# The row of a product-key expert stage in SBUF, copied by VectorE, instead of in PSUM, copied by ScalarE

### What is the reference?

```python
def block_fn(xb):                      # 128 tokens, 1024 features, float32
    qd = (xb @ w_query).reshape(-1, 8, 2, 128)
    ...                                # scores, top 16 of each side, top 16 of the sums
    g = softmax(top_s)
    u = expert_down[idx]               # idx: 8 x 16 experts for each token
    act = gelu(einsum('thkd,td->thk', u, xb))
    return einsum('thk,thkd->td', g * act, expert_up[idx])
```

### Which lines change?

The row h2 gets a buffer of its own in SBUF (128 x 1024 float32). VectorE copies it there from the router's buffer at the start of each tile, after its own dots of the tile before; ScalarE no longer copies it. The dots read it from SBUF. PSUM banks 2 and 3, now unused by the dots, take the router's transposes of h2, which were in banks 4 and 5, and TensorE's wait for the router's scores ahead of them goes.

```diff
     def tensor(self, pe, n):
         g, nc = self.g, self.g.nc
         pe.wait_ge(self.h2_in, n * 16 + 16)
-        if not own:
-            pe.wait_ge(self.s_kept, n * 4)
         for k in range(KD):
-            last = nc.tensor.transpose(g.ps[:, 4 * 512 + k * P:4 * 512 + (k + 1) * P], self.h2[:, k * P:(k + 1) * P],
+            last = nc.tensor.transpose(g.ps[:, 2 * 512 + k * P:2 * 512 + (k + 1) * P], self.h2[:, k * P:(k + 1) * P],
                                        g.ident[:])
...
-        A(self.h2T[:].rearrange("p k r -> p (k r)"), g.ps[:, 4 * 512:6 * 512], ACT.Copy).then_inc(self.h2T_kept, 1)
+        A(self.h2T[:].rearrange("p k r -> p (k r)"), g.ps[:, 2 * 512:4 * 512], ACT.Copy).then_inc(self.h2T_kept, 1)
...
-        idx, gate = sb("idx", [P, SLOTS], U32), sb("gate", [P, SLOTS])
-        h2_ps = g.ps[:, 2 * 512:4 * 512]
+        idx, gate, h2 = sb("idx", [P, SLOTS], U32), sb("gate", [P, SLOTS]), sb("h2", [P, D])
...
         def _(pe):
             pe.sem_inc(summed, RING)
-            drive(rt.tensor(pe, 0, own=True), 99)
+            drive(rt.tensor(pe, 0), 99)
...
         def _(act):
...
                 route = rt.scalar(act, n + 1)
-                if not first:
-                    act.wait_ge(dotted, n * SLOTS)
-                act.wait_ge(rt.h2_in, n * 16 + 16)
-                A(h2_ps, rt.h2[:], ACT.Copy).then_inc(h2_kept, 1)
...
         def _(dve):
...
                 route = rt.vector(dve, n + 1)
+                if not first:
+                    dve.wait_ge(dotted, n * SLOTS)
+                V.tensor_copy(h2[:], rt.h2[:]).then_inc(h2_kept, 1)
                 dve.wait_ge(h2_kept, n + 1)
                 for k in range(SLOTS):
                     dve.wait_ge(landed[k % RING], n * PER + 16 * (k // RING) + 16)
-                    dot(k % RING, h2_ps, dots[:, k:k + 1], dotted)
+                    dot(k % RING, h2[:], dots[:, k:k + 1], dotted)
```

More of the change, by code:

```diff
@@ L1476, in load_constants, with tensor @@
                 sp.dma_start(self.keys[:], self.g.io["sub_keys"]).then_inc(self.keys_in, 16)
-    def tensor(self, pe, n, own=False):
+    def tensor(self, pe, n):
         g, nc = self.g, self.g.nc
         pe.wait_ge(self.h2_in, n * 16 + 16)
-        if not own:
-            pe.wait_ge(self.s_kept, n * 4)
         for k in range(KD):
-            last = nc.tensor.transpose(g.ps[:, 4 * 512 + k * P:4 * 512 + (k + 1) * P], self.h2[:, k * P:(k + 1) * P],
+            last = nc.tensor.transpose(g.ps[:, 2 * 512 + k * P:2 * 512 + (k + 1) * P], self.h2[:, k * P:(k + 1) * P],
                                        g.ident[:])
```

### Where does the old version spend its time?

The page is one execution under the profiler, slowest core; times in us unless marked ns, Lnnn a source line. Parts: engine busy times, 40 slices in busy tenths (PEclk is TensorE's granted clock), DMA queues, the critical chain, the costliest instruction groups (busy, mean ns, idle before and its releaser), DMA issues.

```text
span 4351.4 us, 39676 instructions
## 1 busy us (share of the span) xinstructions
PE 3477.1 (80%) x11633; PEld 1918.4 (44%) x11633; DVE 2340.8 (54%) x4722; ACT 1058.0 (24%) x3027; POOL 1123.2 (26%) x1232
## 2 busy tenths in 40 slices
PE   7699997469997687797787788778779778878875
PEld 1698775135555343352353344334325334434422
DVE  0652111736662767457556646645745755664674
ACT  1110112124432222222222222222222222222222
POOL 0020110400000233333333333333333333333332
PEclk9799998679998898899899899889889989989988
DMA  7233210742223799999999999999999999999996
GB/s 275 70 97 118 81 63 25 255 166 82 87 92 135 308 387 397 372 389 388 371 382 377 372 382 384 375 376 381 368 379 384 393 380 382 386 381 386 406 376 263
DMA packets 210634, 1269.30 MB, mean 292 GB/s; under 512 B 25875, under 2 KB 51099, under 8 KB 74060
## 3 DMA queue, kind: packets, MB, share of 16 engines
q0 software_dynamic: 159504, 1114.68, 65.1%
q1 hardware_dynamic: 50902, 152.03, 10.0%
HBM read 1218.26 MB, written 48.36 MB: 291 GB/s over the span
## 4 chain that ended last, share of the span: by engine, by line
PE 30%; DMA 26%; issue 6%; ACT 4%; DVE 3%; POOL 0%; POOLq 0%; ACTq 0%; DVEq 0%; SPq 0%
PE ps L1774 27%; DMA e_buf<-in_experts,e_idx 25%; PE ps L1504 3%; ACT e_wts L1819 2%; DVE e_buf L1847 2%; ACT e_diag L1823 1%; ACT e_acts L1817 1%; POOL e_buf L1741 0%; DMA e_buf<-in_experts,e_idxT 0%; DMA r_wq<-in_w_query 0%; DVE r_row L1593 0%; DVE r_work L1592 0%; DVE r_work L1589 0%; POOLq L58 0%; PE ps L1792 0%
## 5 line engine op out<-in xcount | busy, mean ns | idle before, releaser
L1774 PE MATMUL ps<-e_buf,e_diag 128*128 128x512 f32 x4096 | 2016.0, 650 | 615.8 <-ACT e_diag L1823 615.1
L1847 DVE SCALAR_TENSOR_TENSOR e_buf<-e_buf,ps 128x1024 f32<-128x1024 f32 x1024 | 1239.3, 1220 | 1095.7 <-DMA e_buf<-in_experts,e_idx 1025.6
L1774 PEld LDWEIGHTS ps<-e_buf,e_diag 128*128 128x128 f32 x4096 | 831.5, 209 | 1730.1 <-issue 980.1
L1741 POOL DMA_INDIRECT e_buf<-in_experts,e_idx x1024 | 974.5, 952 | 1796.1 <-PE ps L1774 1740.5
L1817 ACT ACTIVATE e_acts<-e_dots 128x4 f32<-128x4 f32 x256 | 52.6, 205 | 2044.3 <-DVE e_buf L1847 2044.2
L1823 ACT ACTIVATE e_diag<-ident,e_wts 128x128 f32<-128x128 f32 x1024 | 327.3, 390 | 25.8
L1504 PEld LDWEIGHTS ps<-r_h2T,r_wq 128*128 128x128 f32 x2304 | 269.3, 193 | 34.1 <-issue 34.1
L1504 PE MATMUL ps<-r_h2T,r_wq 128*128 128x128 f32 x2304 | 269.9, 276 | 3.1 <-DMA r_wq<-in_w_query 3.1
L830 PE MATMUL ps<-xo_w_out,xo_catT 128*128 128x512 f32 x512 | 224.6, 592 | 1.7 <-DVE xo_x L863 1.7
L1819 ACT ACTIVATE e_wts<-e_acts,e_gate 128x1 f32<-128x1 f32 x1024 | 218.5, 284 | 8.3
L74 PE MATMUL ps<-p_wth,hT_high 128*128 128x512 f32 (+1 forms) x432 | 170.6, 395 | 10.9 <-PEq L413 10.9
(11 more groups left out here) (338 smaller groups left out, 3007.2 us busy)
## 6 DMA issues: line engine op xcount, KB each, us to landing
w_mod_sb<-in_w_mod SPq DMA_DIRECT2D x12, 2048.0 KB, 8.4
e_buf<-in_experts,e_idx POOLq DMA_INDIRECT x1024, 9.0
p_wt<-in_w_rows SPq DMA_DIRECT2D x6, 2048.0 KB
proj_d<-p_ev POOLq DMA_DIRECT2D x48, 256.0 KB, 2.3
x_zgv<-proj_d SPq DMA_DIRECT2D x8, 1536.0 KB
p_w<-in_w_chan SPq DMA_DIRECT2D x20, 512.0 KB, 4.3
r_wq<-in_w_query SPq DMA_DIRECT2D x4, 2048.0 KB, 20.3
xbc_d<-p_res POOLq DMA_DIRECT2D x12, 516.0 KB, 3.0
```

The source lines that it names most:

```text
L1741: return pool.indirect_dma_start(out=buf[s][:], out_offset=None, in_=io["experts"], in_offset=bass.IndirectOffsetOnAxis(ap=numbers, axis=0 ...
L1774: last = nc.tensor.matmul(g.bank(cols), diag[:, k % RING, :], buf[k % RING][:, D + cols * 512:D + (cols + 1) * 512], start=(k == 0), stop= ...
L1847: V.scalar_tensor_tensor(out=down, in0=down, scalar=1.0, in1=row, op0=ALU.mult, op1=ALU.mult, accum_out=out).then_inc(sem, 1)
```

### What were the times without the change?

| | before |
|---|---|
| time, median of 3 | 4352.86 us (4346.2 to 4353.81) |
| profiled execution: time, span | 4352.86 us, 4351.4 us |
| TensorE busy | 3477.1 us (80%) |
| VectorE busy | 2340.8 us (54%) |
| ScalarE busy | 1058.0 us (24%) |
| GpSimd busy | 1123.2 us (26%) |
| granted TensorE clock, mean | 0.905 |
| gathers through the software queue | 1114.68 MB, 65.1% of 16 DMA engines' span |
| from 2520 to 2880 us | DMA share 0.97, 383 GB/s |

### Faster or slower?

New time over old: 1.0107, so slower.

| | before | after |
|---|---|---|
| time, median of 4 | 4349.53 us | 4391.98 us (4389.1 to 4394.91) |
| ratio | 1 | 1.0107, 95% interval 1.009 to 1.0124 |
| GpSimd busy | 1123.2 us | 1348.0 us |
| VectorE busy | 2340.8 us | 2354.8 us |
| ScalarE busy | 1058.0 us | 1050.6 us |

What follows compares the result with a forecast made beforehand. The expert stage's ring of eight buffers was taken to set the pace; held gather issues add 128 x 0.35 = 45 us, less a small boundary gain, giving 4394 us, range 4340 to 4465 (slower 0.75, same 0.15, faster 0.10).

Steps and rivals of the forecast that it cites:

- The cause: Expert stage: dots with two SBUF operands hold gathers issued beside them, as line 1645 did: 1.49 us instead of 0.94.
- the rows it names: Profile rows of the kernel before, cited for gathers taking 0.94 us beside present dots and 1.49 beside line 1645.
- The size of a hold: Expert stage: dots cover 1.22 of each 2.8 us; near 45% of issues held some 0.8 us, 0.35 on average.
- turns of the ring: Expert stage: eight buffers cycle through gather, dots, weights, sums, next gather; 128 turns over 2850 us, about 22 us each.
- That late issues reach the end of the kernel: Expert stage: one issue in each turn of the eight buffers lies on the path, 128 x 0.35 = 45 us.
- way to the other side: GpSimd's 0.77 us slack between issues absorbs the hold, boundary waits come back in part: 4330 us; faster given 0.10.
- The gain at the tile boundaries: Tile start: VectorE's 56.0 us wait for ScalarE's copy goes, but the fourth dot awaits its data; gain 0 to 10 us.

### Why was the prediction right?

**The cause: right.** It was said that dots with two SBUF operands hold the gathers that GpSimd issues beside them until the dot ends. That is the main cause of the measured slowdown, 42 us between the medians (1.07%, or 46 us, between the means). Putting only the row into SBUF, with the copy still on ScalarE, cost 0.91% (0.69 to 1.12) and raised a gather's issue from 952 to 1167 ns, as the whole change did; moving only the copy to VectorE, into PSUM, left it at 955 ns and cost 0.22% (0.05 to 0.4). The dots' own length, as forecast, hardly moved: 1227 ns against 1220. The Trainium skill states this in "SBUF — State Buffer", section "SBUF: two separate sides": VectorE and GpSimd share a pair of SBUF ports, taken as an exclusive lock for a whole instruction, and a VectorE operation with two SBUF inputs counts against a GpSimd operation that reads SBUF. The trace agrees on this side: the gather issued at 2188.09, with 1.13 us of a dot ahead of it, took 1.95 us instead of 0.94.

**How it was read from the trace of before.** The final scaling of line 1645, once a tile, already had two SBUF tensors, and a gather issued beside it took 1.49 us. The prediction set against it that gathers beside the dots take 0.94 us, which the rows it names don't show; the trace does, for 484 gathers. The scaling wasn't the only sample: 16 gathers of the old kernel, the first one of the stage aside, took over 1.0 us, and each began beside a VectorE operation with two SBUF tensors, 5 beside the scaling and 11 beside the router's operations of lines 1579, 1589 and 1592. One of these, in the kernel before:

```profile
1723.32 1.23 DVE L1592 TENSOR_TENSOR r_work<-r_work,r_inum 128x1024 f32<-128x1024 f32 x1
1723.56 1.80 POOL L1741 DMA_INDIRECT e_buf<-in_experts,e_idx  x1 [0.77 <-PE ps L1774]
```

Rare rows of the old kernel were the sample of what the new one would do beside 1024 dots.

**The size of a hold: too large, and made up for elsewhere.** The prediction took 45% of the issues held by 0.8 us, 0.35 on average. Measured: 435 of 1024 (42%) began beside a dot with over 0.1 us left, and they took 1.44 us, a hold of 0.49; the average gather rose by 0.215. An issue falls anywhere in a dot, so half the dot's length was the term to take, not two thirds. What made up for it: a held gather also delays the start of the next. From the end of the slot's last matmul, gathers ended 1.818 us later before and 2.099 after, so 0.28 us were lost on each, of which 0.215 is the hold and 0.066 a later start. With one such issue in each of 128 turns of the ring that is 36 us, near the 42 measured; the forecast was 45. That the forecast time came so near is in part luck: the hold was taken too large, the later start wasn't in the sum, and the moved copy, which was to gain 0 to 10 us, cost 0.22% where it was made alone. Nor is it shown that each turn pays the whole 0.28 us: in the profiled executions a turn of the ring grew by 0.28 us after the change (22.33 to 22.61), but by 0.14 us with only the row in SBUF, where the issues were 0.30 us late.

**That late issues reach the end of the kernel: right.** The prediction's way to the other side was that GpSimd's 0.77 us of idle time between issues would absorb the holds. It doesn't, because it isn't slack: a gather starts 0.78 us (median) after the slot's last matmul ends, before and after the change alike, so nearly all of it is the time from the release to the start. The slack is what lies between the usual spacing of issues, 1.72 us (median), and the closest one seen, 1.25 us, about 0.47 us. Of the long holds it absorbs a part only. With two small copies on GpSimd ahead of each gather and the row in PSUM, so with no hold at all, issues ended 0.17 us late and the kernel took 4373.4 us, 0.59% more. The DMA engines then run dry more often. These are the stretches of 1440 to 4280 us, before and after (busy time of each engine, granted clock, DMA share, GB/s):

```profile
1440.00:4280.00 2840.00, 2252.73 (x6423) 1100.06 (x6424) 1732.11 (x3961) 729.40 (x2481) 970.37 (x1031) 0.91 0.97 382
```

```profile
1440.00:4280.00 2840.00, 2235.35 (x6371) 1093.18 (x6372) 1729.13 (x3939) 713.78 (x2445) 1180.85 (x1020) 0.90 0.95 378
```

The DMA share fell from 0.97 to 0.95 and the rate from 382 to 378 GB/s, or 1.05%. Of a stretch of 2840 us that is 30 us, and the two profiled executions are 33 us apart (spans of 4351.4 and 4384.4 us); 1020 gather and index instructions of GpSimd fit where 1031 did.

**The gain at the tile boundaries: right to count it as nothing.** VectorE had waited 56 us for ScalarE's copy, and that wait went: the first dot of a tile now begins 4.57 us after the last one of the tile before, against 8.01. But the fourth dot, which releases ScalarE for the group, ends 13.69 us after it, against 13.76, since it waits for its own data. The forecast allowed 0 to 10 us of gain; the kernel with only the copy moved showed none, it was 0.05 to 0.4% slower. Why that small cost exists wasn't settled.

**Open.** Half of the dots from SBUF cost 0.80%, more than half of the whole, and three small copies ahead of every second gather cost 0.55% at a mean lateness of only 0.11 us. So the mean lateness orders the kernels roughly; which issues of a turn weigh most wasn't separated. The new banks of the router's transposes and TensorE's wait that went weren't tried alone; the row in SBUF (0.91%) and the moved copy (0.22%) add up to 1.13%, which leaves nothing for them within about 0.3%.

### What carries over to other kernels?

Where GpSimd issues DMAs whose start is on the path, look at what VectorE's two-tensor operations read: one operand in PSUM left the gathers at 0.94 us, both in SBUF held them until the operation ended, and no row of VectorE itself tells of it, as its operation grew by 7 ns only. Look for a rare long instance of the same instruction in the old trace, and see what ran beside it. A long wait that goes away is a gain only if what comes behind it was not waiting for something else; here 3.4 us less at each boundary left 0.07 us at the fourth dot.

### What did the runs show of the hardware that was not expected?

- A gather's issue holds a dot only at its very start. After the change 30 gathers began within 0.045 us after a dot. One was held and took 2.00 us; the other 29 took 0.94 to 0.97 us, and the dots beside them took 1.26 to 1.30 us instead of 1.22 to 1.23, each ending 1.26 us after the gather's start. Before the change 30 gathers began so as well, and no dot of that kernel took over 1.223 us. One such pair after the change:

```profile
2450.19 1.30 DVE L1840 SCALAR_TENSOR_TENSOR e_buf<-e_buf,e_h 128x1024 f32<-128x1024 f32 x1 [1.08 <-DMA e_buf<-in_experts,e_idx]
2450.23 0.94 POOL L1738 DMA_INDIRECT e_buf<-in_experts,e_idx  x1 [0.31 <-issue]
```

  The 328 dots that began later, 0.05 to 0.94 us after the start of an issue that was still going on, took 1.225 us on average and 1.227 at most. The Trainium skill, "SBUF — State Buffer", section "SBUF: two separate sides", says that whichever of the two starts first gets the pair for the whole instruction and the other fully blocks. Here these 29 dots were the first by their recorded starts, by up to 0.044 us, and yet the gather went ahead; and the issue delayed a dot by 0.03 to 0.08 us, not for its 0.94 us. The measurement decides.
- A gather that starts within the last 0.1 us of a dot isn't held (56 of 57 took 0.94 to 0.96 us; one took 1.98). Otherwise, but for those that got in ahead of the dot, a gather takes 0.94 us plus what was left of the dot less 0.10 to 0.13 us. None took over 2.0 us, so no gather was held by two operations in a row, though VectorE often runs them back to back.
- A small GpSimd copy ahead of a gather is nearly free: it took 0.24 us, the gather started 0.03 us later and took 0.03 us longer (981 ns against 952), and the kernel took 0.16% more (0 to 0.32). Two took 0.41 us together, not 0.48.
